# A transformer block on eight cores: weights stored in the order of their slots, with the key and value columns as one matrix

## The diff under test

The host lays out every weight that is streamed as [column group, slot, partition, 2 x columns], so that a slot is one block and a partition's two row pieces stand together: 4 KB for 512 columns. The columns `kc` to `vs`, `ga`, and `kw` to `ng` become one matrix `w_kva` of 424 columns. A slot's load becomes one DMA of one contiguous run in each partition; a key and value slot was three DMAs. In the stage buffer the run is contiguous too, so a 424-column slot is read with a row pitch of 424 elements and not 512. The first layers of the compression (`nsa_wk1`, `nsa_wv1`) are stored by partition, so that their loads read 4 KB of a partition together and not four rows of 1 KB.

```diff
-                self.loaded = 16 * len(g.src(j))
+                self.loaded = 16
...
-        def rows(mat, col0, ncols=512, row0=0):
-            return lambda j: [(0, ncols, mat[row0 + 256 * j:row0 + 256 * j + 256, col0:col0 + ncols]
-                               .rearrange("(k p) n -> p k n", p=P))]
+        def tiles(name, g=0):
+            return lambda j: w[name][g, j]
...
+        def run(x_):
+            return stage[x_.stage][:, :, :].rearrange("p k n -> p (k n)")[:, 0:2 * x_.g.ncols]
+
+        def staged(x_):
+            return run(x_).rearrange("p (k n) -> p k n", k=2)
...
-            for c0, c1, ap in x_.g.src(x_.j):
-                sp.dma_start(stage[x_.stage][:, :, c0:c1], ap).then_inc(w_loaded[x_.stage], 16)
+            sp.dma_start(run(x_), x_.g.src(x_.j)).then_inc(w_loaded[x_.stage], 16)
...
-            src, dst = stage[x_.stage][:, :, 0:n], WH[x_.part][:, :, 0:n]
+            src, dst = staged(x_), WH[x_.part][:, :, 0:n]
...
-            eng.tensor_tensor(WL[x_.part][:, :, 0:n], stage[x_.stage][:, :, 0:n],
+            eng.tensor_tensor(WL[x_.part][:, :, 0:n], staged(x_),
...
-        w_in = w["w_in"]
-
-        def kv_columns(j):
-            r = w_in[256 * j:256 * j + 256, :]
-            return [(a, b, r[:, c:c + b - a].rearrange("(k p) n -> p k n", p=P))
-                    for a, b, c in ((0, CMP_W + KV_GA, COL["kc"]), (CMP_W + KV_GA, CMP_W + KV_KW, COL["ga"]),
-                                    (CMP_W + KV_KW, CMP_W + KV_W, COL["kw"]))]
...
-        KVA = Product("N", kv_columns, 4, list(range(NT)),
+        KVA = Product("N", tiles("w_kva"), 4, list(range(NT)),
...
-        UP = [own(rows(w["w_up"], 512 * i), 4, i % 2, None) for i in range(CH)]
-        DOWN = [own(rows(w["w_down"], 512 * g), 2 * CH, 2 + g, None) for g in range(2)]
+        UP = [own(tiles("w_up", i), 4, i % 2, None) for i in range(CH)]
+        DOWN = [own(tiles("w_down", g), 2 * CH, 2 + g, None) for g in range(2)]
...
-                        sp.dma_start(w1[n % 2][:, :, :], src.rearrange("(m q) n -> q m n", q=P)[:, c:c + 4, :]).then_inc(w1_in[n % 2], 16)
+                        sp.dma_start(w1[n % 2][:, :, :], src[:, c:c + 4, :]).then_inc(w1_in[n % 2], 16)
...
+    def slots_of(mat, cols):
+
+        n = mat.shape[1] // cols
+        a = mat.reshape(mat.shape[0] // 256, 2, P, n, cols).transpose(3, 0, 2, 1, 4)
+        return np.ascontiguousarray(a.reshape(n, mat.shape[0] // 256, P, 2 * cols))
+
+    w_in = shared.pop("w_in")
+    for name in ("gq", "gk", "gv", "gr", "sq", "sk", "sv", "nq", "mg"):
+        width = dict(SIZES)[name]
+        shared["w_" + name] = slots_of(w_in[:, COL[name]:COL[name] + width], 512)
+    shared["w_kva"] = slots_of(np.concatenate([w_in[:, COL["kc"]:COL["kw"]], w_in[:, COL["ga"]:COL["ga"] + RANK],
+                                               w_in[:, COL["kw"]:COL["mg"]]], axis=1), CMP_W + KV_W)
+    for name in ("w_br_gla", "w_br_sb", "w_br_nsa", "w_out", "w_up", "w_down"):
+        shared[name] = slots_of(shared[name], 512)
+    for name in ("nsa_wk1", "nsa_wv1"):
+        shared[name] = np.ascontiguousarray(shared[name].reshape(CMP_BLOCK * ND // P, P, CMP_HID).transpose(1, 0, 2))
```

More of the change, by code:

```diff
@@ L308, in wait_emptied @@
             eng.wait_ge(emptied[g.banks[i]], g.use_at[i] + 1)
-        w_in = w["w_in"]
-        def kv_columns(j):
-            r = w_in[256 * j:256 * j + 256, :]
-            return [(a, b, r[:, c:c + b - a].rearrange("(k p) n -> p k n", p=P))
-                    for a, b, c in ((0, CMP_W + KV_GA, COL["kc"]), (CMP_W + KV_GA, CMP_W + KV_KW, COL["ga"]),
-                                    (CMP_W + KV_KW, CMP_W + KV_W, COL["kw"]))]
         def halves(kind, col):
             if kind == "T":
-                return [Product("T", rows(w_in, COL[col]), 4, [0, 1, 2, 3], [(m, h * HALF) for m in range(4)]) for h in range(2)]
-            return [Product("N", rows(w_in, COL[col]), 4, [0, 1, 2, 3], [(4 * h + t, 512) for t in range(4)]) for h in range(2)]
+                return [Product("T", tiles("w_" + col), 4, [0, 1, 2, 3], [(m, h * HALF) for m in range(4)]) for h in range(2)]
@@ L325, in own @@
+            return [Product("N", tiles("w_" + col), 4, [0, 1, 2, 3], [(4 * h + t, 512) for t in range(4)]) for h in range(2)]
         def own(src, nslots, b, tile):
             return Product("N", src, nslots, [b], [(tile, 512)])
-        KVA = Product("N", kv_columns, 4, list(range(NT)),
+        KVA = Product("N", tiles("w_kva"), 4, list(range(NT)),
                       [(t, CMP_W + (KV_KW if t < WT0 else KV_W)) for t in range(NT)], ncols=CMP_W + KV_W)
         GV = halves("N", "gv")
-        GQ, GR, NQ = (own(rows(w_in, COL[n]), 4, 4 + i, OWN) for i, n in enumerate(("gq", "gr", "nq")))
+        GQ, GR, NQ = (own(tiles("w_" + n), 4, 4 + i, OWN) for i, n in enumerate(("gq", "gr", "nq")))
@@ L332, in build @@
         GK = halves("T", "gk")
         SK, SV = halves("T", "sk"), halves("N", "sv")
-        SQ = own(rows(w_in, COL["sq"]), 4, 0, OWN)
-        MG = [own(rows(w_in, COL["mg"] + 512 * g), 4, (g + 1) % 2, OWN) for g in range(6)]
-        GLA_BR, SB_BR, NSA_BR = ([own(rows(w[n], 512 * g), 2, b + g, None) for g in range(2)]
+        SQ = own(tiles("w_sq"), 4, 0, OWN)
+        MG = [own(tiles("w_mg", g), 4, (g + 1) % 2, OWN) for g in range(6)]
+        GLA_BR, SB_BR, NSA_BR = ([own(tiles(n, g), 2, b + g, None) for g in range(2)]
@@ L338, in build @@
                                  for n, b in (("w_br_gla", 2), ("w_br_sb", 0), ("w_br_nsa", 4)))
-        WO = [own(rows(w["w_out"], 512 * g), 4, 2 + g, None) for g in range(2)]
+        WO = [own(tiles("w_out", g), 4, 2 + g, None) for g in range(2)]
         CH = FF // 512
-        UP = [own(rows(w["w_up"], 512 * i), 4, i % 2, None) for i in range(CH)]
-        DOWN = [own(rows(w["w_down"], 512 * g), 2 * CH, 2 + g, None) for g in range(2)]
+        UP = [own(tiles("w_up", i), 4, i % 2, None) for i in range(CH)]
```

## The computation

```python
h = _rms(x, ln_mix_g)                        # x: 1024 x 1024
proj = h @ w_in                              # w_in: 1024 x (many column ranges)
(gq, gk, gv, ga, gr, sq, sk, sv, nq, nkc, nvc, nks, nvs, nkw, nvw, ngate, mgate) = split(proj)
o_gla = _gla(gq, gk, gv, ga, gr, gla_w_a2, gla_b_a, gla_norm_g)        # widths 512, 512, 512, 16, 512
o_sb = _stick_breaking(sq, sk, sv)                                     # widths 512, 512, 512
o_nsa = _nsa(nq, nkc, nvc, nks, nvs, nkw, nvw, ngate, ...)             # widths 512, 6 x 64, 24
g_a, g_b, g_c = split(sigmoid(mgate), 3)                               # width 3072
merged = g_a * (o_gla @ w_br_gla) + g_b * (o_sb @ w_br_sb) + g_c * (o_nsa @ w_br_nsa)
x = x + merged @ w_out                                                 # 1024 x 1024
h = _rms(x, ln_mlp_g)
x = x + square(relu(h @ w_up)) @ w_down                                # 1024 x 4096, 4096 x 1024
```

## The kernel as it stood

| | |
|---|---|
| runs (us) | 584.4, 590.11, 593.26; median 590.11 |
| the profiled execution | 583.03 us, span of its slowest core 581.2 us |
| spans of the eight cores | 567.7 to 581.2 us |
| TensorE matmul busy | 526.4 us (91%) |
| VectorE busy | 357.5 us (62%) |
| ScalarE busy | 304.9 us (52%) |
| GpSimd busy | 107.7 us (19%) |
| DMA queue of the loads | 57148 packets, 107.49 MB, 62.5% of 16 engines |

### Profiler output for the unedited kernel

How to read it: one execution, slowest core, us unless ns; L and a number is a source line. 1 busy time by engine, 2 the same in 40 slices (tenths; PEclk the granted TensorE clock), 3 DMA queues, 4 the chain that set the end, 5 groups by cost and what they waited for, 6 DMA issues and landing times.

```text
span 581.2 us, 6992 instructions; the slowest of 8 cores (567.7 to 581.2 us)
## 1 busy us (share of the span) xinstructions
PE 526.4 (91%) x2621; PEld 427.0 (73%) x2621; DVE 357.5 (62%) x460; ACT 304.9 (52%) x437; POOL 107.7 (19%) x56
## 2 busy tenths in 40 slices
PE   1979979998999999979599999998898789999987
PEld 1979856775887888757477786777687667788866
DVE  2255698443144503594564446636999898899885
ACT  2674876425211122141143357568786966888672
POOL 1000000000001855652222116773000000000000
PEclk9989997999999999998799999999999997999999
DMA  7996625988430512189005138556698979999981
GB/s 191 324 309 173 185 68 142 279 232 222 142 92 25 123 60 73 36 213 262 1 13 171 38 95 283 166 171 192 163 309 261 336 207 297 306 305 319 302 297 46
DMA packets 57181, 107.93 MB, mean 186 GB/s; under 512 B 6003, under 2 KB 12403, under 8 KB 57148
## 3 DMA queue, kind: packets, MB, share of 16 engines
q1 hardware_dynamic: 57148, 107.49, 62.5%
HBM read 105.87 MB, written 0.56 MB: 183 GB/s over the span
## 4 chain that ended last, share of the span: by engine, by line
PE 32%; DVE 11%; DMA 5%; ACT 4%; issue 3%; SPq 2%; ACTq 0%; DVEq 0%
PE bank L282 19%; DVE wl L259 5%; PE bank L1340 4%; DMA stage<-w_down 3%; SPq L230 2%; PE bank L1325 2%; DMA cb_table<-bias_rev 2%; PE bank L1299 1%; PE bank L1301 1%; ACT wh L247 1%; PE bank L1303 1%; PE bank L1651 1%; PE bank L1675 1%; DVE ssp L1771 1%; DVE nq L1483 0%
## 5 line engine op out<-in xcount | busy, mean ns | idle before, releaser
L259 DVE TENSOR_TENSOR wl<-stage,wh 128x1024 fp32r<-128x1024 f32 (+1 forms) x128 | 151.9, 1216 | 56.3 <-ACT wh L247 54.2
L247 ACT CAST wh<-stage 128x1024 fp32r<-128x1024 f32 (+1 forms) x144 | 148.0, 1047 | 68.7 <-PE bank L282 59.5
L282 PE MATMUL bank<-wh,hH 128*128 128x512 f32 (+2 forms) x272 | 110.9, 408 | 15.5 <-DVE hL L797 15.5
L282 PE MATMUL bank<-wl,hH 128*128 128x512 f32 (+2 forms) x272 | 106.4, 391 | 0.0
L282 PE MATMUL bank<-wh,hL 128*128 128x512 f32 (+2 forms) x272 | 105.9, 389 | 0.0
L259 POOL TENSOR_TENSOR wl<-stage,wh 128x1024 fp32r<-128x1024 f32 x32 | 76.8, 2409 | 47.9 <-ACT wh L247 46.7
L282 PEld LDWEIGHTS bank<-wh,hH 128*128 128x128 f32 x272 | 53.9, 198 | 28.3 <-DVE hL L797 16.2
L245 POOL TENSOR_TENSOR wh<-stage,one 128x1024 fp32r<-128x1024 f32 x15 | 29.0, 1935 | 240.8 <-POOLq L506 184.0
L282 PEld LDWEIGHTS bank<-wl,hH 128*128 128x128 f32 x272 | 53.7, 197 | 9.4
L282 PEld LDWEIGHTS bank<-wh,hL 128*128 128x128 f32 x272 | 54.0, 198 | 7.0
L282 PE MATMUL bank<-hH,wh 128*128 128x512 f32 x128 | 51.1, 399 | 0.0
(11 more groups left out here) (315 smaller groups left out, 839.6 us busy)
## 6 DMA issues: line engine op xcount, KB each, us to landing
stage<-w_in SPq DMA_DIRECT2D x72, 512.0 KB, 5.9
stage<-w_up SPq DMA_DIRECT2D x32, 512.0 KB, 7.8
stage<-w_down SPq DMA_DIRECT2D x32, 512.0 KB, 11.5
xt<-xt SPq DMA_DIRECT2D x8, 512.0 KB, 10.9
xrow<-x SPq DMA_DIRECT2D x8, 512.0 KB, 12.5
table<-bias_rev SPq DMA_DIRECT2D x8, 512.0 KB, 5.6
stage<-w_out SPq DMA_DIRECT2D x8, 512.0 KB, 7.0
cb_table<-bias_rev SPq DMA_DIRECT2D x6, 512.0 KB, 11.9
```

Of the source, the lines that this page charges most:

```text
L247: ins = eng.copy(dst, src)
L259: eng.tensor_tensor(WL[x_.part][:, :, 0:n], stage[x_.stage][:, :, 0:n], WH[x_.part][:, :, 0:n].bitcast(F32), ALU.subtract).then_inc(w_low[ ...
L282: last = pe.matmul(dst, lhs, rhs, start=(j == 0 and n == 0), stop=(j == g.nslots - 1 and n == 5))
```

## Timing with the edit

Run time went down by 0.69%.

| | before | changed |
|---|---|---|
| median of 20 runs | 584.76 us | 579.74 us |
| ratio, 95% interval | | 0.9931, 0.9907 to 0.9956 |
| span of the slowest core in the profiled execution | 581.2 us | 578.5 us |
| packets of the load queue, MB | 57148, 107.49 | 31420, 107.49 |

The change takes 0.7% off, 4.0 us of 583.5 (2.6 to 5.4). The ratio compares the means without the executions in which one die ran at a lower clock or that were over 1.5% above the fastest, 583.5 us (16 runs) and 579.5 us (16 runs); the medians in the table are those of all runs. The 590.1 us from which the forecast started were the median of three runs; twenty put it at 584.8 us.

The account below looks back on a forecast made before the run. The kernel was taken as bound by different things in different stretches, the change acting only on the DMA. 4.5 + 3 + 1 = 8.5 us off 590.1 gave 581.6 us, range 571 to 589.

Parts of the forecast that it names:

- The 3 us for the feed-forward part: Feed-forward part: the 70 matmuls of 482 to 500 us would take 15.3 us and not 18; 3 us counted.
- TensorE's fullness caps the gain: Feed-forward part: TensorE and VectorE are nearly full, 137 matmuls in 30 us, so only 3 us was counted.
- 4 KB packets move 10 to 15% more: Feed-forward part, DMA full: 297 GB/s with 2 KB packets against 330 GB/s early, so 4 KB packets give 10 to 15% more.
- The opening's 4.5 us: Opening: key and value slots fall from about 2.9 to 1.2 us; three precede x's last columns: 5 us, 4.5 counted.
- The forecast's scenario for slower: Larger weight packets delay small and bias table loads, and eight cores' earlier bursts collide in memory: some 5 us net, 595 us.
- The 1 us for earlier slots: Between 60 and 395 us, where TensorE is mostly the limit, slots arriving earlier were counted as 1 us.

Follow-up runs that it names:

- the first experiments: Four kernels beside the kernel before: key/value matrix alone 0.999; branch, output, up, down weights in slot order alone 0.9923; changed kernel with 2 KB packets 0.9888, half feed-forward loads 0.9929.

## Review

### Why the prediction was right in direction and twice too large

The forecast was 8.5 us off, made of 4.5 us in the opening, 3 us in the feed-forward part and 1 us between. The measured gain is 4.0 us (2.6 to 5.4). That 579.74 us lies so close to the 581.6 us that was named is luck: the forecast started from 590.1 us, and the kernel before is itself at 584.8 us.

**The main cause is one wait near the end of the feed-forward part.** The part streams 64 slots of 512 KB while the DMA is full (0.97 to 1.00). Before, its loads trailed TensorE: the last slot landed 86.9 us after the part's first matmul. VectorE makes the last hidden tile `u` in order behind the splits of these slots, and on six of eight cores TensorE stood still for it, 1.2 to 3.0 us; on three of them the granted clock was then at its lower level for 3.4 to 6.8 us. The 48 matmuls around this wait took 13.2 us before and 10.5 us with the change, which makes the last slot land at 81.1 us. The first 336 matmuls took 75.3 and 75.6 us: nothing was gained in them. The part as a whole took 94.9 and 92.4 us. The wait shows on 12 of the 16 cores of the two kernels whose feed-forward weights lie in rows, and on no core of the four whose weights lie in blocks and are loaded whole. With only the branch, output, up and down weights in slot order the wait is gone and the kernel took 0.9923 of the time before (0.9884 to 0.9963), as much as the whole change (0.9931).

**The 3 us for the feed-forward part came out near (2.5 us), but not for the reason given.** The forecast took them from 482 to 500 us, where 70 matmuls took 18 us and would take 15.3 us at the later pace, and put the difference down to late loads. With the change 72 matmuls ran there in 18 us. The granted clock was 0.87 before and 0.89 after, so most of that slack was the clock's, which faster loads did not give back. The gain came some 60 us later, from the wait for the last `u`, which the forecast did not look at. The size is luck; that TensorE's fullness caps the gain was right. TensorE's own time for the part is 91.0 us at full granted clock. With half of the bytes of these loads left out the DMA fell from full to 60% busy, and the kernel's ratio was 0.9929, the same as with the change: for the loads there was no more to give.

**That 4 KB packets move 10 to 15% more was wrong.** It was read off two stretches of one core, 330 against 297 GB/s, with different loads in them. Packet by packet, over all cores at 500 to 545 us, 2048 bytes took 103.1 ns before and 4096 bytes took 197.0 ns after: 4.5% less for the same bytes. The rate over the first 60 us of the part went from 308 to 322 GB/s. The medians, 84 ns for 2048 bytes and 159 ns for 4096, show the fixed cost: about 9 ns of a packet don't depend on its size (2 x 84 - 159), and a packet of 4 bytes takes 9 ns. The Trainium skill, "DMA: Bandwidth & Descriptors", section "Why small descriptors are slow (HBM only)", names a fixed overhead of about 3 bus cycles for each packet and 32 bytes of descriptor metadata for each operation; the traces agree in kind, with some 9 ns. The error did no harm to the sum, since TensorE's limit capped the gain. Nor was the larger packet needed for it: with the same blocks of memory loaded in 2 KB packets (103.8 ns each) the last slot landed at 85.5 us, 1.4 us earlier than before, which was enough: the wait for the last `u` was gone on all cores, the part took 92.2 us and the kernel 0.9888 of the time before (0.9825 to 0.9951). So the slot as one block brings the gain in either form of packet; why it does in the small one stays open.

**The opening's 4.5 us was the step that failed, twice.** First in size: a small packet was put at 60 ns, a slot at 2.9 us before and 1.2 us after, and three slots at 5 us. Over 8 to 40 us and all cores, packets of 64 bytes took 11 ns, of 608 bytes 44, of 1024 bytes 64, so a key and value slot cost 256 x 119 / 16 = 1.9 us of all engines; as 128 packets of 172 ns it costs 1.4. That is half a microsecond a slot and not 1.7. The parts of h were ready 2.6 us earlier (39.2 against 41.8 us) and not 4.5; what the fewer issues add to the four slots was not told apart. Then in reach: that gain did not get to the end. With the key and value columns as one matrix and nothing else changed, the kernel took 0.999 of the time before (0.9949 to 1.0031). With the whole change but these slots in three loads again, it took 0.9936 (0.9897 to 0.9975), against 0.9931 with them.

**It went into a wait for the bias tables, some 200 us later.** The sparse attention begins with eight 512 KB bias tables, and the stretch from the first copy of a table to the last has a floor of about 9.1 us set by the engines. In the three kernels with the slow opening, where the key and value slots come in three loads, it took 9.9, 10.1 and 9.1 us; in the four with the fast opening, where they are one load, and whole tables 11.8, 11.3, 11.0 and 11.0. On the means 1.6 us are given back there (9.7 and 11.3), of the 2.3 us by which these openings are shorter (41.7 and 39.4). It is the tables that are late: the last one landed 9.7 to 10.4 us after its issue, by kernel, and 8.1 to 9.1 us with the slow opening. The rest goes with the clock behind the wait: from the last copy to the end of the sparse attention the four kernels took 119.2 us at a mean granted clock of 0.981, and the three 118.3 us at 0.989. Together the 1.6 and 0.9 us are all of the 2.3. With six of the tables halved, the two stretches fell to 9.6 and 118.1 us, at 0.993. Each of these kernels stands with one profiled execution. The forecast's scenario for slower named the tables, but blamed larger packets of weights ahead of them. The table packets of the first 8 us, which share the queue with no weights yet, took 312 to 335 ns in the four kernels and 290 to 304 ns in the three (means of eight cores, which range from some 200 to 460 ns), and in two of the four kernels with the fast opening the weights behind them still came in 2 KB packets. So larger weight packets are not needed for it. Why the tables' own packets are slower when the stage is reached after a faster opening stays open; cores that read at the same moment were not told apart.

**The 1 us for earlier slots is not seen.** From the opening to the first table load the cores took 205.2 us before and 206.2 us after; TensorE is busy there and its granted clock was 0.981 and 0.974.

What stays open is how the stretches add up to 4.0 us. The mean span of the eight cores in the two traces fell by 1.0 us only (574.5 to 573.5), with the clock lower in two stretches of the changed kernel. Over the executions compared the mean span of all cores fell by 2.8 us (574.7 to 571.9, the former in executions beside the first experiments), and that of the slowest core, which the metric counts, by 4.0. The wait that went struck the cores unequally (10.7 to 17.0 us for the same 48 matmuls), so it may cost the slowest core more than the mean one; this was not tested.

### What to carry to other kernels

When a full DMA feeds a full TensorE, find TensorE's own time for the stretch (here 91.0 of 94.9 us) before pricing faster loads: it caps the gain, and a small lead of the loads is enough to collect it. Then find the wait that the loads end, by counting matmuls at both ends of it: a stretch that is slow because of the clock looks like one that is short of loads, until its granted clock is read. Read the cost of a packet from packets of its own size, over all cores, not from the rate of a mixed window. A gain at the start counts only after every later stretch whose transfers are nearly as long as its work: one of those can take it back without any line of it having changed.

### What the runs showed of the hardware that was not expected

- Small packets are cheap here: in a full queue 64 bytes took 11 ns, 608 bytes 44 ns, 1024 bytes 64 ns and 2048 bytes 103 ns. Bytes per ns go from 6 to 20, but three pieces of a row cost only 119 ns against 172/2 = 86 ns for the same row's share of one 3.4 KB piece.
- SyncE's issue of a 512 KB load in the feed-forward part took 418 to 1189 ns in the median, by core, and up to 4336 ns, as 256 packets in the full queue, and 328 ns as 128 packets. With the same blocks in 2 KB packets the medians were 368 to 728 ns, and the longest 3436 ns.
- A wait of 2.4 to 3.0 us of TensorE, 83 to 84 us into the feed-forward part, was followed on three cores by 3.4 to 6.8 us at the lower level of the granted clock, 1.2 GHz, in which a matmul of 512 columns took 0.63 us and not 0.39.
- Eight cores at once moved 308 GB/s each with 2 KB packets and 322 GB/s with 4 KB packets, mean of the cores over the first 60 us of the feed-forward part, while their queues were full. The Trainium skill, "DMA: Bandwidth & Descriptors", section "Specifications", puts the share of one core at about 358 GB/s; the traces stay 10 to 14% below that.
- Tables read as overlapping rows of one small tensor cost 290 to 335 ns for a 4 KB packet at the start of their stage, mean of eight cores, against 197 ns for a weight's in the feed-forward part. Whether the overlap or the stage is the reason was not tested.
